# Transposes moved from the matrix engine to DMA in a conditioned hybrid decoder layer on eight cores

**Trace summary.** One profiled execution on the slowest core, in us unless ns is written; L12 is line 12 of the kernel. 1 busy time (PEld: TensorE's weight loads), 2 busy tenths in 40 slices (PEclk: granted clock), 3 DMA queues, 4 the chain that ended last, 5 costly groups with the idle time before them and its releaser, 6 DMA issues.

```text
span 1296.8 us, 20324 instructions; the slowest of 8 cores (1292.6 to 1296.8 us)
## 1 busy us (share of the span) xinstructions
PE 1245.9 (96%) x7678; PEld 684.0 (53%) x7678; DVE 695.3 (54%) x1353; ACT 568.7 (44%) x1088; POOL 109.6 (8%) x148
## 2 busy tenths in 40 slices
PE   2999999999999999999999999999999999999998
PEld 1545655667666646666644444455444444444443
DVE  2783244877423466666754334677433475556534
ACT  2764457565222255554533336755212265444112
POOL 6261000000000000000000000000000000000000
PEclk9989999999999999999999999999999999999999
DMA  9995405585987364433457652533825573314602
GB/s 162 182 209 91 66 1 84 88 127 84 189 154 117 66 131 78 85 61 70 76 137 158 141 92 45 86 66 68 160 42 89 105 122 65 68 33 77 103 16 114
DMA packets 35158, 126.65 MB, mean 98 GB/s; under 512 B 2804, under 2 KB 3060, under 8 KB 35064
## 3 DMA queue, kind: packets, MB, share of 16 engines
q0 software_dynamic: 28144, 101.61, 48.0%
q1 hardware_dynamic: 6920, 23.73, 5.6%
HBM read 214.34 MB, written 8.39 MB: 172 GB/s over the span
## 4 chain that ended last, share of the span: by engine, by line
PE 88%; DVE 4%; DMA 3%; ACT 3%; issue 1%; POOL 0%; ACTq 0%; DVEq 0%; POOLq 0%
PE psum L558 50%; PE psum L891 12%; PE psum L811 8%; PE psum L862 5%; PE psum L712 4%; DMA arena<-xin 2%; PE psum L584 2%; PE psum L679 1%; PE psum L541 1%; DMA wslot<-w_ada 1%; DVE arena L1453 1%; PE psum L752 1%; PE psum L753 1%; PE psum L522 1%; ACT sqj L1085 0%
## 5 line engine op out<-in xcount | busy, mean ns | idle before, releaser
L558 PE MATMUL psum<-arena,wslot 128*128 128x512 bf16 (+1 forms) x4000 | 718.6, 337 | 7.1 <-ACT arena L988 4.2
L558 PEld LDWEIGHTS psum<-arena,wslot 128*128 128x128 bf16 x4000 | 388.0, 98 | 305.1 <-issue 13.2
L1014 ACT ACTIVATE arena<-psum,pcol_t 128x512 bf16<-128x512 f32 (+2 forms) x180 | 105.8, 601 | 221.4 <-PE psum L558 219.8
L891 PE MATMUL psum<-wslot,arena 128*128 128x512 bf16 x704 | 152.7, 379 | 1.2 <-ACT arena L988 1.2
L811 PE MATMUL psum<-arena,wslot 128*128 128x512 bf16 (+1 forms) x640 | 116.3, 336 | 0.0
L971 ACT ACTIVATE sqj<-arena 128x1024 bf16<-128x1024 f32 (+3 forms) x50 | 52.7, 1054 | 138.1 <-DVE arena L1696 99.5
L891 PEld LDWEIGHTS psum<-wslot,arena 128*128 128x128 bf16 x704 | 68.7, 98 | 83.9 <-issue 1.7
L1165 ACT ACTIVATE arena<-arena 128x1028 f32<-128x1028 f32 (+3 forms) x48 | 47.5, 989 | 117.4 <-DVE arena L1663 117.4
L811 PEld LDWEIGHTS psum<-arena,wslot 128*128 128x128 bf16 x640 | 62.4, 97 | 48.7
L1661 DVE SCALAR_TENSOR_TENSOR arena<-arena,pcol_t 128x1028 f32<-128x1028 f32 (+3 forms) x48 | 57.5, 1198 | 41.9 <-ACT arena L1164 41.9
L1014 ACT ACTIVATE arena<-psum 128x512 f32<-128x512 f32 (+1 forms) x110 | 53.7, 506 | 26.3 <-PE psum L558 26.3
(11 more groups left out here) (204 smaller groups left out, 1185.0 us busy)
## 6 DMA issues: line engine op xcount, KB each, us to landing
wslot<-w_in POOLq DMA_DIRECT2D x32, 1024.0 KB, 12.7
wslot<-w_ada POOLq DMA_DIRECT2D x12, 1024.0 KB, 15.0
wslot<-w_up_a POOLq DMA_DIRECT2D x10, 1024.0 KB, 11.3
wslot<-w_up_g POOLq DMA_DIRECT2D x10, 1024.0 KB, 14.8
arena<-xin SPq DMA_DIRECT2D x16, 512.0 KB, 15.4
wslot<-w_down POOLq DMA_DIRECT2D x8, 1024.0 KB, 10.3
y<-arena SPq DMA_DIRECT2D x16, 512.0 KB, 2.7
xt<-xin SPq DMA_DIRECT2D x10, 512.0 KB, 4.6
```

The lines of the kernel that those rows point to most:

```text
L558: ins = pe.matmul(psum[:, b, 0:n], lhsT=w[:, k, col0:col0 + 128], rhs=K.hT[:, k, t0:t0 + n], start=(k == 0), stop=(k == 7))
L891: ins = pe.matmul(psum[:, b, :], lhsT=K.act[jj][:, t0:t0 + 128], rhs=w[:, jj % 8, :], start=(jj == 0), stop=(jj == NFF - 1))
L1014: act.activation(out=out[:, t0:t0 + n], in_=psum[:, P.of(name + (i,)), 0:n], func=func, **kw)._wait_ge(*T.at("psum", *name, i)).then_inc(* ...
```

**Timings so far.**

| what | value |
|---|---|
| time, median of 3 runs | 1300.18 us (1297.66 to 1301.31) |
| profiled execution, span of the slowest core | 1296.8 us |
| spans of the cores | 1292.6 to 1296.8 us |
| busy: TensorE, VectorE, ScalarE, GpSimd | 1245.9, 695.3, 568.7, 109.6 us |
| DMA, mean over the span | 98 GB/s, 126.65 MB in packets |

**Computes.**

```python
def mixer(h, ...):
    proj = h @ w_in + b_in
    xin, bg, cg, q, k, v, o, ig, fg, gate_c, gate_m = jnp.split(proj, _split_points(), axis=-1)
    p_conv = (bg * causal_dwconv(cg * xin, conv_mix_w)) @ w_proj_conv
    hm = mlstm_chunkwise(q, k, v, ig, fg)        # chunks of 128 tokens, state C (128 x 256 per head)
    hm = rmsnorm(hm, mlstm_head_g)               # per head
    hm = jax.nn.sigmoid(o) * hm
    p_mlstm = hm @ w_proj_mlstm
    z = jax.nn.sigmoid(gate_c) * p_conv + jax.nn.sigmoid(gate_m) * p_mlstm
    return z @ w_out

def conv_ffn(h, w_up, conv_ffn_w, w_down):
    a, gt = jnp.split(h @ w_up, 2, axis=-1)
    return (jax.nn.silu(causal_dwconv(a, conv_ffn_w)) * gt) @ w_down

def reference(x, c, ...):
    sh1, sc1, gt1, sh2, sc2, gt2 = jnp.split((jax.nn.silu(c) @ w_ada + b_ada)[:, None, :], 6, axis=-1)
    h = rmsnorm(x, g_norm_mix) * (1.0 + sc1) + sh1
    x = x + gt1 * mixer(h, ...)
    h = rmsnorm(x, g_norm_ffn) * (1.0 + sc2) + sh2
    x = x + gt2 * conv_ffn(h, w_up, conv_ffn_w, w_down)
    return rmsnorm(x, g_final)
```

**Patch.** Four kinds of transposes leave TensorE and become crossbar transposes (`dma_start_transpose`, bf16, SBUF to SBUF) on SyncE's queue: the keys of both stages (one transfer for each head), the read-outs hm of chunks 1 to 6 of stage 0 and 0 to 5 of stage 1, the rows before the up projection of both stages (all but the four halo rows, whose eight matmuls share one bank), and the rows of the second stage's first norm. What was read out of PSUM with gain and shift is now scaled in place in hT: by VectorE for h2, by VectorE and ScalarE for the first norm. The keys are weighted in place, a read-out is gated by one operation instead of two. These uses stand later in the engines' orders than the uses they replace. Three weight tiles wait on a transpose's landing before they load (HOLD): the third tiles of up's first half, each behind the last h2 transpose of its stage, and the second stage's q behind the last transpose of its first norm. The grouping of h2's chunks changes in stage 0, and SyncE's order is rearranged around the transposes. The diff, cut to its core:

```diff
-          "h2": [[[0, 1], [2, 3], [4, 5], [6, 7], [8]], [[0, 1], [2, 3], [4, 5], [6, 7]]]}
+          "h2": [[[0], [1, 2], [3, 4], [5, 6], [7, 8]], [[0, 1], [2, 3], [4, 5], [6, 7]]]}
+
+TURNED = {"hm": ({1, 2, 3, 4, 5, 6}, {0, 1, 2, 3, 4, 5}), "h2": (set(range(1, 9)), set(range(8))), "f": (set(), set(range(8))), "k": (True, True)}
...
+def key_by_dma(st, c):
+    return TURNED["k"][st] and CHUNKS[st][c][1] == 128
...
-        mem += [(m, ("S", c)), (m + 1.0, ("K", c)), (m + 4.0, ("X", c, 0)), (m + 4.01, ("X", c, 1)), (m + 7.0, ("P", c, 0)), (m + 8.0, ("P", c, 1)),
-                (late, ("D", c, 0)), (late + 1.0, ("D", c, 1))]
+        mem += [(m, ("S", c)), (m + 4.0, ("X", c, 0)), (m + 4.01, ("X", c, 1)), (m + 7.0, ("P", c, 0)), (m + 8.0, ("P", c, 1))]
+        if not key_by_dma(st, c):
+            mem.append((m + 1.0, ("K", c)))
+        if not turned("hm", st, c):
+            mem += [(late, ("D", c, 0)), (late + 1.0, ("D", c, 1))]
...
+        if key_by_dma(st, c):
+            dve.append((when["S", c] + 0.5, ("K", c)))
+        if turned("hm", st, c):
+            sp.append((x + 8.0, ("T", c)))
+            dve.append((max(x + 26.0, when["o", 7, nb - 1] + 3.0 + 2.0 * c), ("D", c)))
...
+OUT_PE = [[("out", 0), ("out", 1), ("out", 2), ("halo", 0)] + [("out", c) for c in range(3, 9)], [("out", c) for c in range(8)]]
+OUT_DVE = [[("out", 0), ("xn", 0), ("out", 1), ("out", 2), ("xn", 1), ("halo", 0), ("out", 3), ("xn", 2), ("out", 4), ("xn", 3), ("scale", 1), ("out", 5), ("xn", 4),
+            ("out", 6), ("xn", 5), ("scale", 2), ("out", 7), ("xn", 6), ("out", 8), ("xn", 7), ("scale", 3), ("xn", 8)],
+           [("out", 0), ("out", 1), ("xn", 0), ("out", 2), ("xn", 1), ("out", 3), ("xn", 2), ("out", 4), ("xn", 3), ("scale", 0), ("out", 5), ("xn", 4),
+            ("out", 6), ("xn", 5), ("scale", 1), ("out", 7), ("xn", 6), ("scale", 2), ("xn", 7)]]
...
+UPSEQ = [[("a", 0, 0), ("a", 1, 0), ("scale", g, 0), ("g", 0, 0), ("g", 1, 0), ("a", 0, 1), ("a", 1, 1), ("g", 0, 1), ("a", 2, 2), ("g", 1, 1)]
+         + [u for j in range(3, NFF) for u in (("a", j, 2), ("g", j - 1, 2))] + [("g", NFF - 1, 2)] for g in (4, 3)]
...
-FRONT_DN = {(0, 4): 0, (1, 0): 1}
+FRONT_DN = {(0, 7): 0, (1, 4): 1}
+
+HOLD = {("ua", 0, 2): ("h2", 0, 8), ("ua", 1, 2): ("h2", 1, 7), ("q", 1): ("f", 1, 7)}
...
+def xnb_free(T, K, name):
+
+    if name[0] in TURNED and turned(*name):
+        return landed(T, K, name)
+    return T.at("psum", *read_by_pe(name))
...
+    def h2_halo():
+        b, olds = P.take(("tr", "h2", 0), "h2halo")
+        freed(olds)
+        ev = T.at("xn", "h2", 0, 0)
+        if T.new("pe", ev):
+            pe.wait_ge(*ev)
+        xn = K.xnb[K.xnb_of["h2", 0, 0]]
+        for k in range(8):
+            ins = pe.matmul(psum[:, b, k * HAL:(k + 1) * HAL], lhsT=xn[0:HAL, k * 128:(k + 1) * 128], rhs=K.identb[0:HAL, 0:HAL], start=True, stop=True)
+        ins.then_inc(*T.up("psum", "tr", "h2", 0, 0))
...
+    def front_turned(g):
+        c0, n = group_cols("f", 1, g)
+        need(*(landed(T, K, ("f", 1, c)) for c in GROUPS["f"][1][g]))
+        for k in range(0, 8, 2):
+            hk = K.hT[:, k, c0:c0 + n]
+            act.activation(out=hk, in_=hk, func=AF.Identity, bias=modc[:, SH1 + k:SH1 + k + 1], scale=K.G1[:, k:k + 1]).then_inc(*T.up("act_out", "tr", "f", 1, g, k))
...
+    def scale_turned(kind, st, g, G, sh0, ks):
+        c0, n = group_cols(kind, st, g)
+        need(*(landed(T, K, (kind, st, c)) for c in GROUPS[kind][st][g]))
+        for k in ks:
+            hk = K.hT[:, k, c0:c0 + n]
+            dve.tensor_scalar(out=hk, in0=hk, scalar1=G[:, k:k + 1], scalar2=modc[:, sh0 + k:sh0 + k + 1], op0=ALU.mult, op1=ALU.add).then_inc(
+                *T.up("dve_out", "tr", kind, st, g, k))
+
+    def h2_scale(st, g):
+        scale_turned("h2", st, g, K.G2, SH2, range(8))
...
+    def weigh_turned(st, c):
+        need(*(T.at(f"kT{h}", st) for h in range(4)))
+        kt = heads(K.ktok[:, c, :], 128)
+        dve.tensor_tensor(out=kt, in0=kt, in1=over_heads(K.gmt["wG"][:, c * 4:c * 4 + 4], 128, 128), op=ALU.mult).then_inc(*T.up("dve_out", "K", st, c))
...
+    def gate_turned(st, c):
+        t0, p, _ = CHUNKS[st][c]
+        need(T.at("sgo", st, 7), landed(T, K, ("hm", st, c)))
+        sgo = K.sgoT[:, :, t0:t0 + 128]
+        dve.tensor_tensor(out=sgo, in0=K.hmT[c % 2], in1=sgo, op=ALU.mult).then_inc(*T.up("dve_out", "D", st, c, 1))
...
+        if key in HOLD:
+            pool.wait_ge(*landed(T, K, HOLD[key]))
...
+    def turn(name, dst):
+        sp.wait_ge(*(T.at("hm", *name[1:]) if name[0] == "hm" else T.at("xn", *name)))
+        sp.dma_start_transpose(out=dst, in_=K.xnb[K.xnb_of[name]][:, 0:D]).then_inc(*T.up(f"turn{K.xnb_of[name]}", *name, n=16))
+
+    def turn_hm(st, c):
+        if turned("hm", st, c - 2):
+            sp.wait_ge(*T.at("dve_out", "D", st, c - 2, 1))
+        elif st == 1:
+            sp.wait_ge(*T.at("xn", "f", 1, (7, 6)[c]))
+        turn(("hm", st, c), K.hmT[c % 2])
+
+    def turn_rows(kind, st, c):
+        t0 = CHUNKS[st][c][0]
+        if c == 1 - st or (kind, c) == ("f", 0):
+            sp.wait_ge(*(T.at("psum", "gm", st, 7, len(TBS[st]) - 1) if kind == "h2" else T.at("psum", "ug", 0, NFF - 1, len(TBS[0]) - 1)))
+        turn((kind, st, c), K.hT[:, :, t0:t0 + 128])
+
+    def turn_keys(st):
+        c0, nb = 1 - st, len(TBS[st])
+        if st == 0:
+            sp.wait_ge(*T.at("psum", "M", 7))
+        else:
+            for c in range(3):
+                sp.wait_ge(*T.at(f"y{c}", 0, c))
+        for h in range(4):
+            sp.wait_ge(*T.at("act_out", "k", st, h, nb - 1))
+            sp.dma_start_transpose(out=K.ktok[:, c0:c0 + 8, h * 128:(h + 1) * 128], in_=K.kT[:, h, C0:C0 + 1024]).then_inc(*T.up(f"kT{h}", st, n=16))
...
+            bada(4, None)
+            load_residual(0, 0)
+        if TURNED["k"][st]:
+            turn_keys(st)
+        for kind, n in MIX[st][3]:
+            if kind == "T":
+                turn_hm(st, n)
+            else:
+                bada(n, {5: 4, 10: 5}[n])
+        if st == 0:
+            bada(11, 10)
+        for c in range(1 - st, NCH[st]):
             load_residual(st, c)
+        for c in range(1 - st, NCH[st]):
+            turn_rows("h2", st, c)
         if st == 0:
             for c in range(8):
                 load_front(c)
+                if c > 0:
+                    turn_rows("f", 1, c - 1)
+            turn_rows("f", 1, 7)
```

More of the change, by code:

```diff
@@ L61, in blocks_in, with turned @@
     return [i for i, (a, m) in enumerate(TBS[st]) if a < t0 + p and t0 < a + m]
+def turned(kind, st, c):
+    return c in TURNED[kind][st]
+def key_by_dma(st, c):
+    return TURNED["k"][st] and CHUNKS[st][c][1] == 128
 ADA_AT = {2: 4, 3: 5, 6: 6, 7: 7}
@@ L122, in mix_orders @@
     dve = [(when[x], ("ev",) + x) for x in pe if x[0] in ("v", "S", "K", "P", "D", "c", "b", "G5", "ada")]
+    sp = [(when["ada", n] + 1.0, ("bada", 5 if n == 4 else 10)) for n in (4, 5)] if st == 0 else []
     for c in range(nch):
         x = when["X", c, 1]
+        if key_by_dma(st, c):
[3 more added lines that the diff above has]
+            dve.append((max(x + 26.0, when["o", 7, nb - 1] + 3.0 + 2.0 * c), ("D", c)))
         act += [(when["X", c, 0] - 4.0 if c == 0 else when["P", c - 1, 1] + 2.5, ("Cb", c)), (x + 3.0, ("sq", c)), (x + 6.5, ("hm", c))]
@@ L133, in mix_orders @@
     order = lambda v: [x for _, x in sorted(v, key=lambda e: e[0])]
-    return pe, order(act), order(dve)
+    return pe, order(act), order(dve), order(sp)
 MIX = [mix_orders(0), mix_orders(1)]
@@ L154 @@
 PASSES = [[(0, None), (1, 0), (2, 1), (3, 2), (4, 3)], [(5, 4), (6, 5), (7, 6), (0, 7)]]
[L156 to L160, removed]
[3 rows of a table removed]
-UPSEQ = [[("tr", g, 0) for g in gs[:-1]] + [("a", 0, 0), ("a", 1, 0), ("tr", gs[-1], 0), ("g", 0, 0), ("g", 1, 0), ("a", 0, 1), ("a", 1, 1), ("g", 0, 1), ("a", 2, 2), ("g", 1, 1)]
-         + [u for j in range(3, NFF) for u in (("a", j, 2), ("g", j - 1, 2))] + [("g", NFF - 1, 2)] for gs in ((3, 4), (3,))]
+OUT_PE = [[("out", 0), ("out", 1), ("out", 2), ("halo", 0)] + [("out", c) for c in range(3, 9)], [("out", c) for c in range(8)]]
[5 more added lines that the diff above has]
+         + [u for j in range(3, NFF) for u in (("a", j, 2), ("g", j - 1, 2))] + [("g", NFF - 1, 2)] for g in (4, 3)]
 GATE_AT = {17: 0, 19: 1, 21: 2}
 GATE_DN = {2: 0, 3: 1, 5: 2}
-FRONT_DN = {(0, 4): 0, (1, 0): 1}
+FRONT_DN = {(0, 7): 0, (1, 4): 1}
+HOLD = {("ua", 0, 2): ("h2", 0, 8), ("ua", 1, 2): ("h2", 1, 7), ("q", 1): ("f", 1, 7)}
 def weight_tiles():
@@ L377, in layout @@
     K.grow8 = sb("grow8", [128, 8])
+    K.halo = K.graw[:].rearrange("p c g -> p (c g)")[:, 0:8 * HAL].rearrange("p (k t) -> p k t", t=HAL)
     K.psum = es.enter_context(nc.psum_tensor("psum", [128, 8, 512], F32))
@@ L411, in layout @@
     K.xt = K.xt + [at("C", i * 4096, [128, D]) for i in range(4)] + [at("A", i * 4096, [128, D]) for i in range(3)]
```

(96 more changed lines are left out.)

**After the run.** The kernel now needs 1.1% more time.

| | before | after |
|---|---|---|
| time, median of 4 runs each | 1299.58 us | 1313.13 us (1309.13 to 1318.08) |
| ratio after to before | | 1.0111, 95% interval 1.0089 to 1.0133 |
| profiled execution, slowest core | 1296.8 us | 1317.0 us |
| spans of the eight cores | 1292.6 to 1296.8 us | 1280.0 to 1317.0 us |

The change made the kernel 1.1% slower. The profiled run is the longest of the four (1318.08 us). Two cores of the profiled run are 13 to 15 us faster than the 1295 us that is typical of before, and one is 22 us slower; the metric takes the slowest. Core 7 is the slowest in two of the four runs, cores 6 and 2 in the others.

A forecast was written before the change was run, and what follows sets the result against it. TensorE, busy 96% of the span, was taken to bound the kernel. Terms of -22 + 10 + 3 gave -9 us, or about -20 if nothing waits; -14 us was put likeliest, so 1286 us, range 1270 to 1304.

The forecast's parts named there:

- 20 to 23 us of gain: On TensorE: removing 352 transposes, at 56 ns each in the dense stream, plus some waits for normed rows, gives 20 to 23 us.
- some 10 us at the ends of the two output projections: End of each stage's output projection: VectorE awaits chunk 5's transpose, then the last chunk's transpose and scaling follow; 4 to 6 us more.
- land after 5 to 8 us: On SyncE's queue: crossbar transposes of 256 KB take 5 to 8 us, estimated from SyncE's other transfers of 512 KB.
- most uses to lie far behind: In the engines' orders: most uses come long after their transposes, except at the end of the output projection.
- The term of 2 to 4 us: Second stage's keys, weighted soon after they are made, and VectorE's order in the mix: perhaps another 2 to 4 us lost.
- the way to the other side: Up and mix, both stages: transposes slow to 15 us, evictions stall, over 10 us lost at each up; 1312 us; slower 0.18.

**Why the prediction was wrong.**

The prediction was 1286 us, 14 us faster than before; measured were 1313.13, 13.6 us slower, outside its range of 1270 to 1304.

1. **The main cause: stage 0's read-outs.** The six crossbar transposes of the memory's read-outs in stage 0's mix land beside a stream of weight loads, up to 28 to 30 us after issue on five of eight cores, where one alone needs 3 to 4. VectorE stands at their gates, 20.7 us in two waits on the slowest core, the evictions behind it stop, TensorE idles 14.1 us, and over the 11 to 12 us that hold each wait's end its granted clock is 0.72 and 0.62. Stage 0's mix took up to 195.5 us instead of 177.3. With these six back on TensorE, and everything else left as changed, the kernel took 1291.15 us, 22 us less than the changed one and 6.9 us less than the kernel before, run beside it.

2. **The step that failed.** The forecast set 20 to 23 us of gain against some 10 us at the ends of the two output projections and 2 to 4 us for stage 1's keys and VectorE's order in the mix. It took a crossbar transpose to land after 5 to 8 us and most uses to lie far behind. The term of 2 to 4 us failed: on the slowest core of the profiled run it was 18.7 us in stage 0's mix (190.9 us, against 172.2 in the kernel with small packets, where no gate waits) and 6.0 us in stage 1's (162.0, against 156.0 on the cores whose keys were on time). The 5 to 8 us came from transfers of larger packets (some 3.4 KB each, 23.73 MB in 6920 before), which land after 2.7 us (stores) or 15.4 (residual rows). The read-outs' uses lie some 16 us behind the issue in VectorE's order, and the landings took up to 30. The forecast had named this mechanism as the way to the other side: transposes slowed beside loads to some 15 us, VectorE in order behind them, about 1312 us. That its time lies so near the measured one is in part luck: it counted on over 10 us lost at up in each stage and more in the mix of both, where up took 9.1 and 5.0 us more on that core and the mix lost against before in stage 0 alone.

3. **Why they land late: turns by packet, and loads that stand.** 486 packets of a transpose went beside 468 of the loads, and 279 beside 278 at the next gate, 256 bytes against 4 KB. The Trainium skill's page "DMA: Bandwidth & Descriptors" (section "Queues, rings and completion order") says that each DMA engine goes round-robin between its queues, a whole packet at a time; the trace's 279 to 278 agrees with it. With the loads' packets cut to a quarter, the longest landing on the slowest core fell from 28.7 to 15.5 us and the mix to 172.2 us on all cores, while the loads moved bytes at about the same rate (1.99 MB in 14 us, 1.79 in 12 before that cut), which speaks against a wait for bytes. On the three cores that lost nothing, turns alone made at most 21.5 to 21.8 us. On the five others 16 to 49 packets of the loads stood for over 2 us each, where the median is 0.32, and the transpose stood with them; with small packets that all but vanished too. The page "Advanced Engine Details and Errata" of the Trainium skill (section "X-Bar Transpose (TRN2)") calls transposes as fast as regular transfers; here 256 KB landed after 3.0 us alone and after up to 30.0 beside loads, so beside other traffic the measurement decides.

4. **Why that costs time: the place of the use.** With transposes as slow (25.7 us on a core that lost nothing) and the gates 12 us later in VectorE's order, the time was 1298.06 us, ratio 1.0000 to the kernel before run beside it (0.9978 to 1.0021), and stage 0's mix took 172.2 to 176.6 us on seven cores, 181.9 on one. A smaller part is what the transposes take from the loads: stage 0's merge took 117.6 to 119.9 us, waiting for modulation tiles, and 115.1 to 117.6 with the read-outs back on TensorE.

5. **What it got right: the gain from the matmuls.** The forecast put 20 to 23 us on the 352 transposes, by 56 ns each in the dense stream rather than by their busy time, which would have given 30.7. Where nothing waits, the parts gave back 5.1 us (stage 0's mix, in the kernel with small packets), 3.6 and 1.8 (output projections), 5.0 (down), 6.9 (stage 1's mix): 22.4 us.

6. **And nearly right: the end of the output projection.** The forecast said 4 to 6 us more in each stage, as VectorE waits for a transpose and scales the last rows late. On the slowest core of the kernel with stage 0's read-outs back on TensorE, up took 167.4 us in stage 0 and 164.2 in stage 1, 7 and 6 more than before: VectorE waits up to 5.80 us for transposes beside up's first loads, scales the last group late, and TensorE idles up to 7.70 us. So the transposes of normed rows before up give back nothing: 5.4 us won in the two output projections, 12.7 lost in up. Cutting up's loads into smaller packets did not help there.

7. **Left out: the spread.** The forecast summed one core's path. The cores' landings differ with the packets of their loads that stand: the cores' spans were 1292.6 to 1296.8 us before and 1280.0 to 1317.0 after, and the slowest of eight is the time.

Not settled: why packets of the loads stand, on some cores and not on others. It shows where transposes meet packets of 4 KB: 0 to 49 of them in stage 0's mix after the change, at most 2 before, at most 1 with the read-outs on TensorE, at most 3 with small packets. Nor was it tried what holding three weight tiles back for a landing changes by itself.

**What to carry to other kernels.**

Before a transpose goes to the crossbar, look at what the other DMA queues do between its issue and its first use: beside packets of 4 KB it ended with the loads, not after its own 3 us. So put the use behind the end of that burst (12 us later gave back 15 us here), or the burst behind the transpose, which was not tried by itself. An engine with a fixed order turns one late landing into a stop for all that it serves. Where eight cores race, judge by the slowest core's landings and not by the median, and price removed TensorE work by its share of the dense stream.

**What was not expected of the hardware.**

- Two queues on the same DMA engines alternated by packet at 486 to 468 and 279 to 278, with sizes of 256 bytes and 4 KB; the crossbar's 256 KB needed 1056 packets.
- A fourth of the packet size on the loads' side let a transpose through in half the time (15.5 instead of 28.7 us at the longest), and cost the loads enough that TensorE waited 5.0 and 5.6 us for two of them elsewhere, 1.6 and 2.7 without the cut.
- Beside crossbar transposes, packets of 4 KB that take 0.32 us in the median stood for up to 6.1 us, 16 to 49 of them in one part of the program on five of eight cores, none on the other three; of packets of 1 KB hardly any did.
- Around the ends of idle times of 4.1 and 10.0 us TensorE's granted clock lay at 0.72 and 0.62 over 11 to 12 us.
